# First stage of a hybrid decoder layer: products of constants ahead of the first tile, a third buffer of squares, and another order of the squares and weight halves on ScalarE and VectorE

**Profile.** How to read it: one execution, slowest core, us unless ns; L and a number is a source line. 1 busy time by engine, 2 the same in 40 slices (tenths; PEclk the granted TensorE clock), 3 DMA queues, 4 the chain that set the end, 5 groups by cost and what they waited for, 6 DMA issues and landing times.

```text
span 467.3 us, 5645 instructions; the slowest of 8 cores (456.1 to 467.3 us)
## 1 busy us (share of the span) xinstructions
PE 428.5 (92%) x2039; PEld 324.1 (69%) x2039; DVE 348.2 (75%) x619; ACT 229.6 (49%) x324; POOL 7.7 (2%) x26
## 2 busy tenths in 40 slices
PE   3799999999999999999999959999995999999973
PEld 0577789999997885567676646765444888887752
DVE  5686878989978659999877466755254899888774
ACT  3543244444087965333333221452156887767671
POOL 6000000000000000000000000000000000000000
PEclk9999999999999999999999977999997999999987
DMA  7997198114244159995798987657795999999921
GB/s 200 317 331 243 24 300 291 46 46 153 109 157 144 43 175 312 298 350 189 204 309 293 224 269 256 241 190 224 218 352 204 301 305 334 343 319 315 377 116 46
DMA packets 30270, 107.12 MB, mean 229 GB/s; under 512 B 3361, under 2 KB 4257, under 8 KB 30242
## 3 DMA queue, kind: packets, MB, share of 16 engines
q1 hardware_dynamic: 30242, 106.76, 70.4%
HBM read 106.22 MB, written 0.52 MB: 228 GB/s over the span
## 4 chain that ended last, share of the span: by engine, by line
PE 73%; DMA 12%; DVE 8%; issue 3%; ACT 2%; SPq 1%; DVEq 0%; ACTq 0%
PE PS L1074 19%; PE PS L939 13%; PE PS L1057 9%; DMA WM<-mod 6%; DMA RAWU<-units 6%; PE PS L1136 5%; PE PS L1290 5%; PE PS L996 4%; PE PS L1115 4%; PE PS L961 3%; PE PS L864 3%; PE PS L1124 2%; DVE SQA L1344 2%; PE PS L973 2%; DVE CACC L1507 1%
## 5 line engine op out<-in xcount | busy, mean ns | idle before, releaser
L1074 PE MATMUL PS<-RAWU,OWNH 128*128 128x512 f32 x128 | 61.5, 613 | 0.5 <-DVE GM L1682 0.5
L758 ACT ACTIVATE PT<-PS 128x512 f32<-128x512 f32 (+1 forms) x32 | 16.5, 542 | 72.9 <-PE PS L1124 72.9
L363 DVE TENSOR_TENSOR LOU<-RAWU,HIU 128x1024 fp32r<-128x1024 f32 x37 | 44.4, 1221 | 5.5 <-ACT HIU L357 5.3
L1325 DVE CUSTOM_DVE_ANT_0 MP<-MP,CROW,COLS 128x1024 f32<-128x1024 f32 x24 | 30.4, 1281 | 14.7 <-DMA MP<-mod_rest 14.6
L357 ACT ACTIVATE HIU<-RAWU 128x1024 fp32r<-128x1024 f32 x37 | 38.3, 1055 | 5.8 <-DMA RAWU<-units 5.5
L1074 PEld LDWEIGHTS PS<-RAWU,OWNH 128*128 128x128 f32 x128 | 22.9, 195 | 20.2 <-issue 19.2
L864 PE MATMUL PS<-HH,HIU 128*128 128x512 f32 x64 | 27.5, 429 | 9.9 <-DVE HL L1362 9.3
L1136 PEld LDWEIGHTS PS<-V,PT 128*128 128x128 f32 x208 | 26.5, 192 | 8.7 <-issue 7.6
L1507 DVE SCALAR_TENSOR_TENSOR CACC<-CVI,COLS,CACC 128x128 f32<-128x128 f32 x120 | 32.3, 346 | 0.0
L1136 PE MATMUL PS<-V,PT 128*128 128x64 f32 x208 | 26.3, 269 | 0.6 <-ACT PT L758 0.6
L864 PE MATMUL PS<-HL,HIU 128*128 128x512 f32 x64 | 26.7, 418 | 0.0
(11 more groups left out here) (288 smaller groups left out, 939.5 us busy)
## 6 DMA issues: line engine op xcount, KB each, us to landing
RAWU<-units SPq DMA_DIRECT2D x119, 512.0 KB, 9.4
MP<-mod_rest SPq DMA_DIRECT2D x24, 512.0 KB, 8.4
RAWX<-units SPq DMA_DIRECT2D x21, 512.0 KB, 9.2
WM<-mod SPq DMA_DIRECT2D x16, 512.0 KB, 10.4
XT<-x_turned SPq DMA_DIRECT2D x8, 512.0 KB, 15.8
RAWU<-mod_rest SPq DMA_DIRECT2D x8, 512.0 KB, 6.3
BM<-b_merge SPq DMA_DIRECT2D x3, 512.0 KB, 7.2
WAX<-w_ax SPq DMA_DIRECT2D x4, 128.0 KB, 6.9
```

The source lines that it names most:

```text
L363: dve.tensor_tensor(low_half(name), raw(name), high_half(name).bitcast(F32), ALU.subtract).then_inc(s["w_lo"], 1)
L1074: last = pe.matmul(out, h[:, k, :], w[:, i, :], start=(k == 0), stop=(k == nk - 1))
L1325: return dve.tensor_tensor_reduce(w, w, CROW[:], 1.0, bias, ALU.mult, ALU.add, out)
```

**Starting point.**

- median of 3 runs: 467.57 us (466.91 to 470.3)
- profiled execution: 469.07 us
- its span, slowest core (core 4): 467.3 us
- spans of the 8 cores: 456.1 to 467.3 us
- busy share in the span: PE, PEld, DVE, ACT, POOL: 92%, 69%, 75%, 49%, 2%
- PE busy in 0 to 50 us, 50 to 75 us: 37.69 us, 23.72 us
- DVE busy in the same two stretches: 33.73 us, 20.80 us
- chain that ended last, by engine: PE 73%, DMA 12%, DVE 8%

**Task.**

```python
def rms_norm(x, g):
    xf = x.astype(jnp.float32)
    y = xf * lax.rsqrt(jnp.mean(xf * xf, axis=-1, keepdims=True) + EPS)
    return (y * g.astype(jnp.float32)).astype(x.dtype)
...
        mod = (c @ w_mod[l] + b_mod[l])[:, None, :]
        sh1, sc1, g1, sh2, sc2, g2 = jnp.split(mod, 6, axis=-1)
        h = rms_norm(x, norm_mix[l]) * (1.0 + sc1) + sh1
        u = h @ w_in[l]
        u_conv, u_q, u_kv, u_gate, u_lx, u_lg = jnp.split(u, IN_SPLITS, axis=-1)
...
        y_lru = rglru_block(u_lx, u_lg, lru_w_conv[l], lru_b_conv[l], lru_w_a[l], lru_b_a[l], lru_w_x[l],
                            lru_b_x[l], lru_lam[l], lru_w_out[l])
```

**Patch.**

- `COLS`, the table of per-channel constants, is loaded after the first tile of `w_mod`, no longer ahead of it.
- TensorE does 20 products of constants (ones by identity, 128 columns each, into a bank that nothing reads before it is written anew) between the broadcast of the conditioning row and the first tile.
- The squares get three buffers, no longer two. ScalarE makes the square of a tile right after its high half.
- On VectorE the dot and scale of tile k are followed directly by the rest of tile k; before, those of tile k + 1 came ahead of the low half of tile k. Sums of squares and low halves of weights stand between the scale and the low half of the same tile. Four sums, no longer three, are done before the last tile is through.
- `lx2` and `lx3` are loaded one tile earlier.
- `turn_beta` comes after the first of the three column spans of `kc`, no longer before `kc`.

```diff
--- before.py
+++ after.py
@@ -183,7 +183,7 @@
         NWM = 4
         WM = at("WM", [P, NWM, D], F32, 160.15625)
         SQA = at("SQA", [P, S], F32, 176.1875)
-        SQB = at("SQB", [P, 2, S], F32, 180.1875)
+        SQB = at("SQB", [P, 3, S], F32, 180.1875)
         RSB = at("RSB", [P, NW], F32, 187.6875)
         CROW = at("CROW", [P, D], F32, 124.125)
         C = at("C", [1, D], F32, 116.125)
@@ -425,7 +425,6 @@
         @block.sync
         def _(sp):
             sp.dma_start(C[:], c_d.unsqueeze(0)).then_inc(s["c_loaded"], 16)
-            sp.dma_start(COLS[:], cols_d).then_inc(s["cols_loaded"], 16)
 
             def load_x(k):
                 sp.dma_start(XT[:, k, :], xt_d[k]).then_inc(x_loaded[k], 16)
@@ -463,10 +462,11 @@
             for k in range(KT):
                 load_mod0(k)
                 if k == 0:
+                    sp.dma_start(COLS[:], cols_d).then_inc(s["cols_loaded"], 16)
                     load_unit("lx0")
                 load_x(k)
-                if k in (2, 4, 5):
-                    load_unit(f"lx{k - 1 if k == 2 else k - 2}")
+                if k in (2, 3, 4):
+                    load_unit(f"lx{k - 1}")
             for k in range(KT):
                 load_mod0(KT + k)
                 if k == 4:
@@ -554,9 +554,9 @@
 
             def square(k):
                 act.wait_ge(x_loaded[k], 16)
-                if k >= 3:
-                    act.wait_ge(s["sq_added"], k - 2)
-                dst = SQB[:, k % 2, :] if k else SQA[:]
+                if k >= 4:
+                    act.wait_ge(s["sq_added"], k - 3)
+                dst = SQB[:, k % 3, :] if k else SQA[:]
                 act.activation(dst, XT[:, k, :], ACT.Square).then_inc(s["x_sq"], 1)
 
             def h_high(k):
@@ -571,25 +571,11 @@
             act.wait_ge(s["c_mm"], 1)
             act.activation(CROW[:], PS[:, 6:8, :], ACT.Copy).then_inc(s["c_ready"], 1)
             hi("lx0")
-            h_high(0)
-            square(0)
-            h_high(1)
-            square(1)
-            h_high(2)
-            hi("lx1")
-            square(2)
-            h_high(3)
-            h_high(4)
-            square(3)
-            hi("lx2")
-            h_high(5)
-            square(4)
-            hi("lx3")
-            h_high(6)
-            square(5)
-            h_high(7)
-            square(6)
-            square(7)
+            for k in range(KT):
+                h_high(k)
+                square(k)
+                if k in (2, 3, 4):
+                    hi(f"lx{k - 1}")
             act.wait_ge(s["x_recip"], 1)
             act.activation(RSTD, RTMP, ACT.Sqrt).then_inc(s["x_rstd"], 1)
             for h in range(2):
@@ -870,6 +856,9 @@
             for h in range(2):
                 last = pe.matmul(PS[:, 6 + h, :], ONES[0:1, :], C[:, h * HW:(h + 1) * HW], start=True, stop=True)
             last.then_inc(s["c_mm"], 1)
+            pe.wait_ge(s["ident_made"], 1)
+            for _ in range(20):
+                pe.matmul(PS[:, 5, 0:P], ONES[:], IDENT[:], start=True, stop=True)
 
             THIRD_AT = [(), (), (0, 1, 2), (3,), (), (4, 5), (6,), (7,)]
             for k in range(KT):
@@ -928,11 +917,14 @@
                     last = pe.matmul(PS[:, 1, 2 * c:2 * c + 2], BT[:, c * P:(c + 1) * P], IDENT[:, P - 2:P], start=True, stop=True)
                 last.then_inc(s["beta_mm"], 1)
 
-            def chan(unit, spans, done=None):
+            def chan(unit, spans, between=None):
 
                 wh, wl = halves(unit, KT)
                 wait_unit(pe, unit)
                 for out, a, n in spans:
+                    if between and a:
+                        between()
+                        between = None
                     i = 0
                     for w, h in ((wh, HH), (wl, HH), (wh, HL)):
                         for k in range(KT):
@@ -1004,8 +996,7 @@
 
             pe.wait_ge(s["lx_ev"], 3)
             pe.wait_ge(s["hl_pad"], 1)
-            turn_beta()
-            chan("kc", full(3))
+            chan("kc", full(3), turn_beta)
             lru_gate(0, 0)
             pe.wait_ge(s["lx_beta"], 1)
             chan("vc", full(0))
@@ -1341,7 +1332,7 @@
 
             def add_squares(k):
                 dve.wait_ge(s["x_sq"], k + 1)
-                dve.tensor_tensor(SQA[:], SQA[:], SQB[:, k % 2, :], ALU.add).then_inc(s["sq_added"], 1)
+                dve.tensor_tensor(SQA[:], SQA[:], SQB[:, k % 3, :], ALU.add).then_inc(s["sq_added"], 1)
                 dve.wait_ge(s["sq_added"], k)
 
             def masks():
@@ -1370,22 +1361,15 @@
 
                 scaled(LXT[:, c, :], PS[:, 2 * c:2 * c + 2, :], 0, S, "lx_ev", 2)
 
-            mod0_row(0)
-            scale_col(0)
-            low("lx0")
-            h_low(0)
-            mod0_row(1)
-            scale_col(1)
-            for k in range(1, KT):
-                if k + 1 < KT:
-                    mod0_row(k + 1)
-                    scale_col(k + 1)
+            for k in range(KT):
+                mod0_row(k)
+                scale_col(k)
+                if k in (2, 4, 5, 6):
+                    add_squares((1, 2, 3, 4)[(2, 4, 5, 6).index(k)])
+                if k in (0, 3, 4, 5):
+                    low(f"lx{max(k - 2, 0)}")
                 h_low(k)
-                if k in (3, 5, 6):
-                    add_squares(k - 2 if k == 3 else k - 3)
-                if k in (2, 4, 5):
-                    low(f"lx{k - 1 if k == 2 else k - 2}")
-            for k in range(4, KT):
+            for k in range(5, KT):
                 add_squares(k)
             lam = col("lam", 0, CC)
             link(dve.tensor_scalar(SPT[0], lam, -1.0, None, ALU.mult))
```

**Predicted.** TensorE was taken to bound the stage. A gain of 2.4 to 4.3 us up to the sum of squares plus 0.8 to 0.9 us from beta summed to 3.2 to 5.2 us, perhaps 1 more: 463.6 us, range 461.0 to 467.3.

**Effect.** The kernel now needs 1.1% less time.

| | before | after |
|---|---|---|
| median | 467.57 us (466.26 to 470.94, 7 runs) | 462.34 us (459.71 to 469.35, 7 runs) |
| ratio after to before | | 0.9892, 95% interval 0.9848 to 0.9936 |
| profiled execution | 469.07 us | 461.94 us |
| span of the slowest core | 467.3 us (core 4) | 459.1 us (core 0) |
| spans of the 8 cores | 456.1 to 467.3 us | 449.6 to 459.1 us |

The change took 5.2 us off the median; the ratio puts the gain at 5.0 us (3.0 to 7.1 us by its interval).

The account below looks back on a forecast made before the run.

Parts of the forecast that it names:

- The bound: Stage of the lx products: TensorE bounds it, 192 products due by 70.3 us, one per 0.23 us; all else is loss.
- The sum of squares was forecast: On TensorE, behind the tiles: start at 49.6 to 51.5 us instead of 53.88, a gain of 2.4 to 4.3 us.
- slow first tile: TensorE, tile 0: twelve products of 0.63 us, 0.43 us apart, lose 2.4 us; constant products should make it fast.
- the waits behind it: TensorE ahead of tiles 1 and 2: waits of 0.9 and 1.5 us for their low halves, listed as losses.
- The table of constants: Start of the stage: lands at 7 to 8 us instead of 4.18, so the first tile comes up to 1.8 us later.
- The slow stretch: TensorE at 57 to 60 us: seven slow products at granted clock 0.5 lose about 1.3 us; may stay.
- Beta turned later: Turn of beta moved behind the first span of kc: spares its wait, 0.8 to 0.9 us.
- The feared delay of the recurrent branch: Beta 1.5 to 3 us later delays this branch on busy VectorE; with a late table, 470 us; slower by over 1%: 0.05.
- the run of sums: VectorE after tile 7: the new order spares these sums, so the waits near 48 and 53 us go.
- Tile 1 was forecast: VectorE: tile 1 comes some 1.8 us earlier, as it no longer waits for tile 2's dot.
- nearly all of it should reach the end: After the stage: few TensorE waits up to 235 us and last-stage loads follow its progress, so nearly all the gain survives.

**Why the prediction came true, and which of its steps did not.**

The prediction was 463.6 us, 461.0 to 467.3; measured were 462.34 us, ratio 0.9892 (0.9848 to 0.9936). A gain of over 1% had been given a chance of 0.38 and one within 1% a chance of 0.57; the interval of the ratio reaches into both.

**The main cause.** In the kernel before, the squares of tiles 4 and 5 stood 6.04 and 4.11 us on ScalarE for a buffer that VectorE had not yet added up. ScalarE works in order, so the high half of `lx3` and those of tiles 6 and 7 stood behind them. On seven of the eight cores TensorE stood 0.5 to 1.5 us for the low half of `lx3` near 42 us. The low half of tile 7 was done at 49.4 us in the mean of the cores; five microseconds of sums followed, TensorE stood 0.5 us for the last, and on four of the eight cores the granted clock fell to 0.5 behind it. With a third buffer put into the kernel before and nothing else, tile 7 was done at 44.5 us, TensorE had no wait for `lx3` or in front of the sum of squares, the clock stayed at full rate, and the products with the shift started 3.8 us earlier; the time ratio was 0.9956 (0.9917 to 0.9996), 2.1 us (0.2 to 3.9). The 3.8 us are the larger part of the 5.6 us gained up to the products with the shift. In the new order on VectorE the low half of a tile no longer stands behind the dot of the next tile, which had waited 1.71 us for its load at tile 2; tiles 1 and 2 come at 17.6 and 21.6 us instead of 18.9 and 23.5, and TensorE had waited for both. The new orders free ScalarE as well: with all of the change but only two buffers no high half stood behind a square and the ratio was 0.9883 (0.9827 to 0.9939). New orders, third buffer and earlier loads together, without the other parts, brought the shift products to 64.6 us, where the whole change has 65.1 us and the kernel before 70.7 us; its ratio was 0.9933 (0.9898 to 0.9967), 3.1 us of the 5.0. The rest of the time goes with the later turn of beta, told below.

**The bound, that TensorE's products fill the stage and all else is loss: right.** The 144 products from the first tile to the sum of squares are 33.4 us at 0.232 us each; from the start of the first to the sum of squares it took 40.8 us before and 36.6 us after in the mean. The sum of squares was forecast at 49.6 to 51.5 us and started at 49.94 us on the slowest core (50.38 in the mean), a gain of 3.9 us (4.1 in the mean) where 2.4 to 4.3 us were forecast.

**The products of constants, to take away a slow first tile that was listed as a loss of 2.4 us: the tile did become fast, the gain did not come.** Products of the first tile last 0.39 us with them and 0.63 us without, after 7.45 us of idling. But taken out of the changed kernel they cost nothing (ratio 0.9884, 0.9844 to 0.9925; sum of squares at 50.02 against 50.38 us), and put into the kernel before they bring nothing (0.9998, 0.996 to 1.0036). The first tile ends faster and TensorE then waits for the low halves of tiles 1 and 2, 0.85 and 0.97 us on the slowest core; without the products the first of these waits is gone and the second is 0.39 us. The prediction listed the slow tile and the waits behind it side by side, but what is taken off the first is added to the second. (The wait for tile 1, put at 0.9 us, was also read too large: on that core the starts stand 0.87 us apart and 0.24 us of it is idle.) The Trainium skill, "TensorE: Matmul & The Clock Gate", section "What's actually happening", says that the throttled clock is the default and activity lifts it; the durations of 0.63 us after idling and 0.39 us behind the products of constants agree.

**The table of constants, forecast to delay the first tile by up to 1.8 us: a term too large.** The table did come late, at 6.76 us on the slowest core instead of 4.18 us (4.9 to 7.4 us over the cores). But the six small operations on it took 2.1 us there, not 3.1, and the rest fitted in front of the arrival of the first x and weights: the first tile started at 13.78 us in the mean, against 13.67 us. Of two kernels without products of constants that differ up to there only in the place of the table, the one with the late table starts its first tile 0.27 us later and its sum of squares 0.2 us later.

**The slow stretch behind the sum of squares, put at 1.3 us and left open ("may stay"): it went, and is worth 0.8 us in the mean, since only four of the eight cores had it.** At a granted clock of 0.5, which is 1.2 GHz, a product of 512 columns lasts 0.63 us. In the kernel before TensorE had stood 0.5 us and then done 16 narrow products, of one column each, ahead of it; after the change it does the same narrow products without having stood, and the clock stays at 1.00 on every core. Over all the kernels that were traced, 14 cores stood 0.5 us there and 8 of them had the fall; 50 cores did not stand and none had it. It went with the third buffer alone and with the new orders alone, and it stayed on four cores with the products of constants alone. The wait goes with the fall, though it does not always bring it; nothing varied the wait by itself.

**A loss that the prediction did not list: the shift rows.** On four cores of the kernel before TensorE waited 0.25 to 2.1 us for the rows of the shift ahead of its products with them, 0.65 us in the mean of eight; in the changed kernel none does, and that is the rest of the 1.5 us gained between the sum of squares and the shift products. That it comes of the change is not shown. Over all the kernels that were traced TensorE waited there on nine cores, among them two of the changed kernel with two buffers (1.05 and 0.87 us), and on each of the nine VectorE had stood 0.85 us or more for rows of `w_mod` just before. So these waits go with the arrival of loads, which differs from execution to execution.

**Beta turned later, forecast at 0.8 to 0.9 us: right in kind, too small.** From the shift products to the merge gates TensorE takes 106.4 us in the three kernels that turn it later and 107.5 us in four kernels that turn it first (107.7 us in the kernel before), 1.05 us. The feared delay of the recurrent branch did not come. In the time it may be more: the three kernels that turn it later have ratios of 0.9883 to 0.9892, the two that have the new orders but turn it first 0.9933 and 0.9942, some 2 us apart. No trace shows where more than 1.05 us would arise.

**What the forecast did not see.** It put the gain at tile 7 down to the run of sums that moved ahead of it, and did not name ScalarE, which in the first 75 us of the kernel before had stood 14.1 us in all, five times, for a sum of squares. It followed the new order tile by tile, and in that order the wait does not arise, so the start of the sum of squares could come out without it. That part of the agreement is luck in two places: a gain (products of constants) and a loss (late table) both came to next to nothing, and they lie on opposite sides. Tile 1 was forecast 1.8 us earlier and came 1.3 us earlier in the mean.

**From the stage to the end, "nearly all of it should reach the end": borne out in the mean of many executions, not by the profiled pair.** At the first product of the merge gates the mean gain is 6.9 us (4.1, 1.5 and 1.3 us), and 8.1 us at TensorE's last product, both read from one execution of each kernel; the time shows 5.0 us (3.0 to 7.1). A part of the difference is the choice of executions. The mean span of the 8 cores is 462.5 us in the profiled execution before and 454.3 us in the one after, 8.2 us apart, but 460.4 us over 25 other executions of the kernel before that the ratios rest on (461.3 us over 10 more) and 455.3 us over 5 of the changed kernel, 5.1 to 6.0 us apart. So the profiled pair lies further apart than the kernels do in the mean, and the 6.9 us, read from that pair, are likely too large; the 0.65 us of the shift rows are a part of them. Behind the merge gates single cores of either kernel differ by more than the gain: up to TensorE's last product they take 273.6 to 282.5 us before and 271.7 to 280.9 us after. The granted clock falls there on some cores and not on others (whole span: 0.985 on the core with 449.6 us, 0.963 on the one with 459.1 us), and the slowest core makes the time. What decides on these falls was not looked into.

**What to carry to other kernels.**

Read the waits of the engine that nobody suspects: a side product that waits for a buffer holds back whatever stands behind it in the same engine's order, so either give it a buffer more or put it where its buffer is free; here each cured it alone (4.9 us at tile 7 by the buffer). A step for the next tile that waits for its load does the same to the last step of this tile. Warming TensorE ahead of its first tile pays only if the second tile is there when the first is done; losses that follow one another are not added up, since what is taken off the first can go into the wait behind it. When the new order is at hand, follow it tile by tile instead of adding up the waits of the old one.

**What the runs showed of the hardware beyond that.**

Four operations on 4 columns each of the table of constants took 2.55 us in the kernel before, while GpSimd was filling tables 1024 and 640 columns wide (4.67 to 7.32 us), and 1.21 us in the changed kernel at 7.63 us, behind these fills, beside three more of 63, 63 and 640 columns (core 0 of both; first line before, second after):

```profile
4.79 2.55 DVE L1316 TENSOR_SCALAR COLS<-COLS 128x4 f32<-128x4 f32 x4
```
```profile
7.63 1.21 DVE L1307 TENSOR_SCALAR COLS<-COLS 128x4 f32<-128x4 f32 x4
```

The Trainium skill, "SBUF — State Buffer", section "SBUF: two separate sides", says that VectorE in a two-port mode and GpSimd take turns at one shared pair of ports, each holding it for a whole instruction. The two rows fit that; no run here separates it from other causes, or shows whether these operations use that mode. In the runs of this case, at least, small operations on VectorE at the start took longer beside the wide fills of GpSimd: all six of them took 3.0 to 3.7 us over the cores before, and 1.6 to 2.9 us with the late table. That is a part of why the late table cost less than its arrival.
